# Recurrent rounds of an RWKV-7 layer on one Trainium2 core: the output gate's product moves to another place in TensorE's order, and the decay and in-context gates move ahead of two chunks of projection

## The chip, the cores and the metric

One core of a Trainium2 chip runs the whole model. The metric is the device time in microseconds of one execution; the median of the runs is compared.

## The reference, cut to what matters

The model has two layers over 512 tokens of width 1024: RWKV-7 time mixing and a SwiGLU feed-forward, then dilated attention and a second feed-forward. The change touches only the time mixing:

```python
w = -jax.nn.softplus(-(w0 + jnp.tanh(xw @ w1) @ w2)) - 0.5
decay = jnp.exp(-jnp.exp(w.astype(jnp.float32)))
a = jax.nn.sigmoid(a0 + (xa @ a1) @ a2)
g = jax.nn.sigmoid(xg @ g1) @ g2
...
y = rwkv7_scan(rh, decay.reshape(B, S, H, N), kh, vh, -kk, kk * ah)
...
out = ((y + bonus.reshape(B, S, D)) * g).astype(h.dtype) @ w_o
```

The scan is a recurrence over tokens with a 64 x 64 state for each of 16 heads. g only multiplies its finished, normalised output.

## The kernel before, in words

Everything is laid out features by tokens. The time mixing goes over head pairs `hp` 0 to 7 (128 features each) in one software pipeline of rounds `k` from -1 to 8, written out by hand for each engine in its own order. Engines meet only through semaphores. In round k TensorE inverts the chunk matrices of pair k (`off_diagonal` and `next_inverse`, levels 1 to 5), turns value, removal key, b and k of that pair to tokens first (`value_flip` and the other flips), solves, forms transitions and read-out, walks pair k-1's state through its eight chunks (`walk`), and prepares pair k+1 (`first_inverse`, `b_scores`, `k_scores`). Between these pieces stand the sixteen slots `project(k, step)`, each one chunk of 128 rows of the projections of later pairs (from round 5 on, of the output projection too).

Two kinds of product alternate on TensorE. The pieces of the recurrence are products on quarters of the array, 64 x 64, four at a time, and so are the slots whose step is in `QUARTERED` (0, 3, 4, 6, 7, 9 to 15) in rounds 0 to 7. The flips by 128 x 128 and the slots 1, 2, 5 and 8 use the whole array. Each float32 matmul stands in the trace as two records.

Banks 0 and 1 of PSUM are passed around among small uses in a fixed order of turns (`SIDE`); the next writer (`fill`) waits until the reader of the last turn has freed the bank (semaphore `bank0_free` or `bank1_free`).

The end of a round, on TensorE: `k_scores(k + 1)` fills banks 0 and 1, which VectorE masks and frees (line 1911); `readout(k)`; slot 14; `gates(k + 2)`, four 64 x 512 products into banks 0 (decay, w) and 1 (a), which ScalarE turns into sigmoids (line 1458, `side`) after its square of the key (line 1468); slot 15; and `output_gate(k - 1)`, two full products of 128 x 512 into bank 0, whose reader is `gated(k - 1)` on VectorE (line 1986). In rounds 6 and 7 there are no gates and slot 15 stands last. The next round begins with `key_norm_ready`, which waits for bank 1 to be freed by the sigmoid of a, and `off_diagonal(k + 1, 1)`.

The start of a round, on TensorE: `off_diagonal(k, 1)`, `walk` 1, slot 0, `next_inverse(k, 1)`, `walk` 2, `value_flip(k)`, slot 1, `off_diagonal(k, 2)`, `walk` 3, slot 2, the flips of removal key and b, `next_inverse(k, 2)`. VectorE's order there: `x_masked(k, 1)` (line 1926, the mask between `off_diagonal` and `next_inverse`), `key_norm`, `walk` 1 (line 1967), `keep_first_chunk(k - 1)` (line 1974, copies the first chunk of pair k-1 to the buffer that `gated` of pair k-2 reads), `keep_inverse(k, 1)` (line 1933), `walk` 2, `decay_sums(k + 1)` (line 1881, a scan), `x_masked(k, 2)` (line 1926 again), `walk` 3. The scan's sums go through GpSimd (line 2394) to ScalarE's exponentials (lines 1492 to 1495), which in ScalarE's order stand behind `keep_inverse(k, 2)` (line 1523).

SyncE issues the loads in its own order; `output_gate_weights(k + 1)` (line 525) waits there until `output_gate(k - 1)` is done, and later loads queue behind it. The wait of `output_early` for the gated pair c is `side_read(pe, 0, "g", c)`.

All matmuls are recorded at line 617 (`mm`) and all transposes at line 620 (`flip`).

Of the kernel before, what the change touches and what calls it, by code (L numbers as in the profile page):

```python
# [20 lines left out]
NHP = D // P  # L21
# [212 lines left out]
def trunk(nc, xT, stream, wo_last, lora_out, pvec, const, rel33, out):  # L234
    with ExitStack() as ctx:
# [159 lines left out]
        def each_iteration(uses):  # L395

            return [(name, k + ahead) for k in range(-2, NHP + 1) for name, ahead in uses
                    if 0 <= k + ahead < NHP]

        SIDE = {0: [("b_tr", 0), ("akv", 0), ("bonus", 1), ("var", -1),  # L400
                    ("first", 1), ("bsc", 1), ("ksc", 1), ("w", 2), ("g", -1)],
                1: [("kk", 1), ("v_tr", 0), ("a_tr", 0), ("k_tr", 0), ("first", 1), ("bsc", 1), ("ksc", 1),
                    ("a", 2)]}
# [211 lines left out]
        def _(pe):  # L615
# [167 lines left out]
            def half(off, e, n=CH):  # L783

                return f(off, n, CH * e, CH * (e + 1))
# [5 lines left out]
            def gates(hp):  # L791
                lw = O_LWA + hp % 2 * 2 * P
                pe.wait_ge(s[f"lwa_in{hp % 2}"], 16 * (hp // 2 + 1))
                fill(0, "w", hp)
                fill(1, "a", hp)
                to = lambda e, c: banks[e][CH * c:CH * (c + 1), :]
                weight = lambda e, c: half(lw + e * P + c * CH, e)
                mm(to(0, 0), weight(0, 0), half(O_TW, 0, S))
                mm(to(1, 1), weight(1, 1), half(O_TA, 1, S))
                mm(to(0, 1), weight(0, 1), half(O_TW, 0, S)).then_inc(s["w_ps"], 1)  # L800
                mm(to(1, 0), weight(1, 0), half(O_TA, 1, S)).then_inc(s["a_ps"], 1)
# [252 lines left out]
            for k in range(-1, NHP + 1):  # L1054
                here, after, before = 0 <= k < NHP, k + 1 < NHP, k >= 1
                if after:
                    key_norm_ready(k + 1)
                if here:
                    off_diagonal(k, 1, (lambda q, h: sum_beside(1, O_Q1, "kk_ps", q, h)) if after else None)
                elif after:  # L1060
                    head_sum(1, O_Q1, "kk_ps")
                if before:
                    walk(k - 1, 1)
                project(k, 0)
                if here:
                    next_inverse(k, 1)
                if before:
                    walk(k - 1, 2)
                if here:
                    value_flip(k)  # L1070
                project(k, 1)
                if here:
                    off_diagonal(k, 2)
                if before:
                    walk(k - 1, 3)
                project(k, 2)
                if here:
                    removal_flip(k)
                    b_flip(k)
                    next_inverse(k, 2)  # L1080
                if before:
                    walk(k - 1, 4)
                project(k, 3)
                if here:
                    a_k_v_ready(k)
                    off_diagonal(k, 3, lambda q, h: a_k_v_piece(k, q, h))
                if before:
                    walk(k - 1, 5)
                project(k, 4)
                if here:  # L1090
                    next_inverse(k, 3)
                    k_flip(k)
                project(k, 5)
                if before:
                    walk(k - 1, 6)
                if after:
                    bonus_ready(k + 1)
                if here:
                    off_diagonal(k, 4, (lambda q, h: sum_beside(0, O_Q1, "bonus_ps", q, h)) if after else None)
                elif after:  # L1100
                    head_sum(0, O_Q1, "bonus_ps")
                if before:
                    walk(k - 1, 7)
                project(k, 6)
                if here:
                    next_inverse(k, 4)
                project(k, 7)
                if before:
                    variance_ready(k - 1)
                if here:  # L1110
                    off_diagonal(k, 5, (lambda q, h: sum_beside(0, O_Y, "var_ps", q, h)) if before else None)
                elif before:
                    head_sum(0, O_Y, "var_ps")
                project(k, 8)
                if here:
                    next_inverse(k, 5)
                    project(k, 9)
                    solve(k)
                if after:
                    first_inverse(k + 1)  # L1120
                if not here:
                    project(k, 9)
                project(k, 10)
                if here:
                    transitions(k)
                project(k, 11)
                if after:
                    b_scores(k + 1)
                project(k, 12)
                project(k, 13)  # L1130
                if after:
                    k_scores(k + 1)
                if here:
                    readout(k)
                project(k, 14)
                if k + 2 < NHP:
                    gates(k + 2)
                    project(k, 15)
                if before:
                    output_gate(k - 1)  # L1140
                if k + 2 >= NHP:
                    project(k, 15)
# [630 lines left out]
        def _(dve):  # L1773
            V = nc.vector
            TT, STT, TS = V.tensor_tensor, V.scalar_tensor_tensor, V.tensor_scalar
            ahead = [0]
# [237 lines left out]
            for k in range(-1, NHP + 1):  # L2014
                here, after, before = 0 <= k < NHP, k + 1 < NHP, k >= 1
                if here:
                    x_masked(k, 1)
                if after:
                    key_norm(k + 1)
                if before:  # L2020
                    walk(k - 1, 1)
                    keep_first_chunk(k - 1)
                if here:
                    keep_inverse(k, 1)
                if before:
                    walk(k - 1, 2)
                if after:
                    decay_sums(k + 1)
                if here:
                    x_masked(k, 2)  # L2030
                if before:
                    walk(k - 1, 3)
                if here:
                    keep_inverse(k, 2)
                if before:
                    walk(k - 1, 4)
                if k == NHP:
                    partial(8)
                if after:
                    unit_key(k + 1)  # L2040
                if here:
                    x_masked(k, 3)
                if before:
                    walk(k - 1, 5)
                if k == NHP - 2:
                    partial(2)
                if k == NHP - 1:
                    partial(5)
                if k == NHP:
                    partial(9)  # L2050
                if after:
                    bonus_terms(k + 1)
                if here:
                    keep_inverse(k, 3)
                if before:
                    walk(k - 1, 6)
                if here:
                    x_masked(k, 4)
                if before:
                    add_states(k - 1)  # L2060
                if after:
                    bonus(k + 1)
                if here:
                    keep_inverse(k, 4)
                if here:
                    x_masked(k, 5)
                    add_far(proj_of_value(k + 2), vin(k + 2))
                    keep_inverse(k, 5)
                    if k == NHP - 2:
                        partial(3)  # L2070
                    keep_solution(k)
                if after:
                    first_masks(k + 1)
                if k == NHP - 1:
                    partial(6)
                if here:
                    transitions(k)
                if k == NHP - 3:
                    partial(0)
                if after:  # L2080
                    score_masks(k + 1, "bsc", O_BU)
                if after:
                    score_masks(k + 1, "ksc", O_KU)
                if here:
                    readout(k)
                if k == NHP - 3:
                    partial(1)
                if k == NHP - 2:
                    partial(4)
                if here:  # L2090
                    add_far(proj_of_key(k + 3), O_KIN + (k + 3) % 2 * S)
                if before:
                    gated(k - 1)
                if k == NHP - 1:
                    partial(7)
# [443 lines left out]
```

## Time and profile before

| | us |
|---|---|
| median of 3 runs | 1768.14 |
| lowest, highest | 1767.28, 1769.16 |
| the profiled execution | 1769.3 |
| its span, first to last instruction | 1767.4 |
| TensorE busy in it | 1740.9 |
| VectorE, ScalarE, GpSimd busy | 898.5, 740.8, 210.5 |

The rounds run from about 130 us to 470 us of the span. Busy time is the union of an engine's instructions. A TensorE record's end is modelled and lies about 0.2 us beyond the point at which the next product can start, so that consecutive records overlap and a short wait doesn't show as idle time of PE; the starts of matmuls and of weight loads (PEld) show it.

### The profile page before, as it was taken

What the parts mean: (1) busy time and instruction counts of PE and PEld (TensorE: products, weight loads), DVE (VectorE), ACT (ScalarE), POOL (GpSimd) and SP (SyncE); (2) the same over time, 40 slices, a digit from 0 to 9 for tenths busy, and PEclk for the clock granted to TensorE, in tenths of its full rate; (3) what the DMA queues carried; (4) which work ended last, traced back from release to release, by engine and by line L of the source; (5) the groups of instructions that cost most, each with busy time, mean ns of one, the idle gap of its engine ahead of it and who ended that gap; (6) DMA issues with size and microseconds to landing.
All of it is one profiled execution on the core that took longest, in us unless ns stands there. A gap on an engine that the chain in (4) does not pass through costs nothing.

```text
span 1767.4 us, 35886 instructions
## 1 busy us (share of the span) xinstructions
PE 1740.9 (99%) x15388; PEld 1351.3 (76%) x15388; DVE 898.5 (51%) x1559; ACT 740.8 (42%) x1285; POOL 210.5 (12%) x180
## 2 busy tenths in 40 slices
PE   7999999999999999999999999999999999999999
PEld 2746666666478888888888888888888888888887
DVE  6825555555554444333555656655656544444321
ACT  6434444442342222222565665565665532222211
POOL 0033444431200000000111111111110000000000
PEclk9999999999999999999999999999999999999999
DMA  3321111122134444433322222222222223333322
GB/s 122 106 65 45 34 33 33 30 66 66 61 123 131 131 131 133 146 100 96 99 86 91 84 81 75 85 83 84 84 84 72 73 95 96 98 100 100 96 95 96
DMA packets 59173, 155.00 MB, mean 88 GB/s; under 512 B 7223, under 2 KB 24167, under 8 KB 59016
## 3 DMA queue, kind: packets, MB, share of 16 engines
q1 hardware_dynamic: 58920, 152.63, 27.8%
q8 instruction: 123, 2.02, 0.5%
q14 instruction: 34, 0.28, 0.1%
q10 hardware_dynamic: 96, 0.07, 0.0%
HBM read 150.51 MB, written 11.61 MB: 92 GB/s over the span
## 4 chain that ended last, share of the span: by engine, by line
PE 95%; DVE 2%; ACT 1%; issue 1%; DMA 1%; POOL 1%; SPq 0%; ACTq 0%; DVEq 0%; POOLq 0%
PE bank L617 92%; PE bank L620 3%; DVE r L2105 0%; DMA f<-xT 0%; DVE f L2118 0%; DMA f<-const 0%; ACT r L1367 0%; DMA f<-stream 0%; DVE r L1783 0%; DVE f L1807 0%; DVE f L1835 0%; DVE r L1844 0%; DVE f L2004 0%; POOL f L2388 0%; ACT f L1458 0%
## 5 line engine op out<-in xcount | busy, mean ns | idle before, releaser
L617 PE MATMUL bank<-r 128*128 128x512 f32 x5424 | 1252.9, 391 | 1.3 <-DVE r L1783 0.8
L617 PEld LDWEIGHTS bank<-r 128*128 128x128 f32 x5424 | 1013.0, 188 | 219.5 <-issue 7.0
L617 PE MATMUL bank<-f 64*64 64x64 f32 (+6 forms) x9532 | 457.7, 279 | 22.0 <-ACT f L1390 4.7
L1783 DVE TENSOR_TENSOR r<-f,r 128x1024 fp32r<-128x1024 f32 x222 | 281.9, 1270 | 363.4 <-ACT r L1367 363.4
L617 PEld LDWEIGHTS bank<-f 64*64 64x64 f32 (+3 forms) x9532 | 290.3, 139 | 182.2 <-issue 113.6
L1367 ACT ACTIVATE r<-f 128x1024 fp32r<-128x1024 f32 x222 | 232.4, 1048 | 146.3 <-PE bank L617 141.2
L2482 POOL TENSOR_TENSOR r<-f,r 128x512 fp32r<-128x512 f32 x48 | 63.9, 1331 | 784.0 <-ACT r L1671 784.0
L1650 ACT ACTIVATE r<-f 128x512 fp32r<-128x512 f32 x44 | 27.8, 632 | 214.7 <-DVE f L2149 214.7
L2179 DVE TENSOR_TENSOR f<-bank,f 128x512 f32<-128x512 f32 x72 | 56.0, 777 | 80.7 <-PE bank L617 78.1
L1682 ACT ACTIVATE f<-bank,f 128x512 f32<-128x512 f32 x48 | 33.0, 688 | 103.8 <-PE bank L617 103.1
L1647 ACT ACTIVATE f<-f 128x512 f32<-128x512 f32 x44 | 27.8, 632 | 110.5 <-DVE f L2137 110.5
L2142 DVE TENSOR_TENSOR f<-bank,f 128x512 f32<-128x512 f32 x44 | 30.4, 691 | 76.3 <-PE bank L617 76.3
L1695 ACT ACTIVATE f<-f 128x256 f32<-128x256 f32 (+1 forms) x128 | 61.7, 483 | 12.5 <-DVE f L2229 12.4
L620 PEld LDWEIGHTS bank<-f 128*128 128x128 f32 x432 | 49.8, 140 | 10.7 <-issue 4.7
L620 PE MATMUL bank<-f 128*128 128x128 f32 x432 | 57.5, 274 | 0.0
L1523 ACT ACTIVATE f<-bank 128x512 f32<-128x512 f32 (+1 forms) x40 | 23.8, 596 | 67.2 <-PE bank L617 67.0
L2219 DVE CUSTOM_DVE_ANT_0 f<-bank,f 128x256 f32<-128x256 f32 (+1 forms) x128 | 45.0, 403 | 12.5 <-PE bank L617 11.6
L2196 DVE SCALAR_TENSOR_TENSOR f<-f 128x512 f32<-128x512 f32 x32 | 37.4, 1168 | 25.3 <-ACT f L1684 25.3
L1926 DVE TENSOR_TENSOR f<-bank,f 128x512 f32<-128x512 f32 x40 | 27.7, 691 | 44.2 <-PE bank L617 44.2
L2137 DVE TENSOR_TENSOR f<-bank,f 128x512 f32<-128x512 f32 x44 | 30.4, 691 | 33.2 <-PE bank L617 27.4
L1686 ACT ACTIVATE f<-bank 128x512 f32<-128x512 f32 x24 | 14.3, 597 | 75.2 <-PE bank L620 75.2
L1933 DVE COPY f<-bank 128x512 f32<-128x512 f32 (+1 forms) x40 | 27.6, 689 | 31.6 <-PE bank L617 31.1
(119 smaller groups left out, 934.2 us busy)
## 6 DMA issues: line engine op xcount, KB each, us to landing
f<-stream SPq DMA_DIRECT2D x246, 512.0 KB, 3.6
bias_copies<-bias_rows SPq DMA_DIRECT2D x48, 192.0 KB, 3.7
f<-xT SPq DMA_DIRECT2D x16, 256.0 KB, 4.5
f<-lora_out SPq DMA_DIRECT2D x16, 128.0 KB, 2.8
f<-bias_copies SPq DMA_DIRECT2D x64, 32.0 KB, 2.4
f<-bias_copies SPq DMA_DIRECT2D x32, 64.0 KB, 2.2
outT<-f SPq DMA_DIRECT2D x8, 256.0 KB, 4.4
f<-const SPq DMA_DIRECT2D x1, 576.0 KB, 3.8
```

The costliest lines, as they stand in the source:

```text
L617: return nc.tensor.matmul(out, lhsT, rhs, start=start, stop=stop, skip_group_check=True)
L620: return nc.tensor.transpose(out, in_, con(C_ID))
L1367: A(r(hi_at(q), 1024), f(O_RAW + p % RAW * 1024, 1024), ACT.Copy)\
L1682: free(A(f(O_QS), banks[4][:, :], ACT.Ln, bias=kol(K_EPS), scale=1.0 / HD), 4)
L1695: A(tile, tile, ACT.Exp, bias=f(sm + 8 + n, 1), accum_out=f(sm + 16 + n, 1))\
L1783: TT(r(lo_at(q), 1024), f(O_RAW + panel_of(q) % RAW * 1024, 1024), rf(hi_at(q), 1024), ALU.subtract).then_inc(s["w_lo"], 1)
L2137: TT(f(O_FT + i % 2 * S), bank_of(t)[:, :], f(O_RSTD), ALU.mult)\
L2142: TT(f(O_FT + (4 + i % 2) * S), banks[(t + 1) % 2][:, :], f(O_RSTD), ALU.mult)\
L2179: TT(out, in0, in1, ALU.mult).then_inc(freed(t), 1)
L2196: STT(by_residue(to), bc(f(O_QR + n % 2 * S), (4, P), (1, 4)), gain, bc(f(O_QS), (4, P), (1, 4)), ALU.mult, ALU.mult).then_inc(s["qk_norm" ...
L2219: ins = V.tensor_tensor_reduce(out=f(O_P + h * 4 * S + n * 2 * P + first, w), in0=banks[b][:, e * 2 * P + first:(e + 1) * 2 * P], in1=f(O_ ...
L2482: TT(r(O_QL), f(O_QQ), rf(O_QH), ALU.subtract).then_inc(s["q_sq_lo"], 1)
```

## The change

`output_gate(hp)` of the pairs 0 to 5 (`gate_early`) leaves the end of round hp+1 and stands in round hp+2 behind slot 1, which follows the value's flip. Pairs 6 and 7 stay. Bank 0's order of turns follows. `gated(hp)` of these pairs goes, on VectorE, from the end of round hp+1 to round hp+2 behind `walk` 2, ahead of `keep_first_chunk` (which moves there in every round) and `decay_sums`. `gates(k + 2)` goes from between slots 14 and 15 to ahead of both, right behind the read-out. No instruction is added or taken away.

```diff
             return [(name, k + ahead) for k in range(-2, NHP + 1) for name, ahead in uses
-                    if 0 <= k + ahead < NHP]
-
-        SIDE = {0: [("b_tr", 0), ("akv", 0), ("bonus", 1), ("var", -1),
+                    if 0 <= k + ahead < NHP and (name != "g" or gate_early(k + ahead) == (ahead == -2))]
+
+        def gate_early(hp):
+            return hp < NHP - 2
+
+        SIDE = {0: [("g", -2), ("b_tr", 0), ("akv", 0), ("bonus", 1), ("var", -1),
                     ("first", 1), ("bsc", 1), ("ksc", 1), ("w", 2), ("g", -1)],
@@ TensorE
                 project(k, 1)
+                if k >= 2 and gate_early(k - 2):
+                    output_gate(k - 2)
                 if here:
                     off_diagonal(k, 2)
@@ TensorE
                     readout(k)
+                if k + 2 < NHP:
+                    gates(k + 2)
                 project(k, 14)
                 if k + 2 < NHP:
-                    gates(k + 2)
                     project(k, 15)
-                if before:
+                if before and not gate_early(k - 1):
                     output_gate(k - 1)
@@ VectorE
                     walk(k - 1, 1)
-                    keep_first_chunk(k - 1)
                 if here:
                     keep_inverse(k, 1)
                 if before:
                     walk(k - 1, 2)
+                if k >= 2 and gate_early(k - 2):
+                    gated(k - 2)
+                if before:
+                    keep_first_chunk(k - 1)
                 if after:
                     decay_sums(k + 1)
@@ VectorE
-                if before:
+                if before and not gate_early(k - 1):
                     gated(k - 1)
```

## Rows read from the trace of the kernel before

**Rows 1.** The page: busy time of TensorE, and the chain that ended last.

```profile
PE 1740.9 (99%) x15388; PEld 1351.3 (76%) x15388; DVE 898.5 (51%) x1559; ACT 740.8 (42%) x1285; POOL 210.5 (12%) x180
...
PE 95%; DVE 2%; ACT 1%; issue 1%; DMA 1%; POOL 1%; SPq 0%; ACTq 0%; DVEq 0%; POOLq 0%
```

**Rows 2.** PE's waits, 100 to 460 us: total, times, longest, in us.

```profile
PE bank L617 <- ACT f L1458: 2.3, 3, 1.4
PE bank L617 <- issue: 2.1, 7, 0.7
```

**Rows 3.** Timeline of weight loads, end of round 4: start, duration, idle before.

```profile
330.88 0.22 PEld L617 LDWEIGHTS bank<-f 64*64 64x64 f32 x4 [0.21 <-issue]
332.01 0.30 PEld L617 LDWEIGHTS bank<-f 128*128 128x128 f32 x2 [0.90 <-ACT f L1458]
332.54 0.19 PEld L617 LDWEIGHTS bank<-f 128*128 128x128 f32 x1 [0.24 <-issue]
...
333.92 0.21 PEld L617 LDWEIGHTS bank<-f 64*64 64x64 f32 x8 [0.76 <-issue]
```

**Rows 4.** Timeline of PE, then of weight loads, end of round 6.

```profile
412.15 3.62 PE L617 MATMUL bank<-f 64*64 64x512 f32 x16
...
413.19 0.30 PEld L617 LDWEIGHTS bank<-f 128*128 128x128 f32 x2 [0.81 <-issue]
...
415.10 0.21 PEld L617 LDWEIGHTS bank<-f 64*64 64x64 f32 x8 [0.76 <-issue]
```

**Rows 5.** Timelines of VectorE and ScalarE, end of round 4.

```profile
328.03 1.29 DVE L1911 TENSOR_TENSOR f<-bank,f 128x512 f32<-128x512 f32 x2 [1.31 <-PE bank L617]
...
331.27 1.26 ACT L1458 ACTIVATE f<-bank,f 128x512 f32<-128x512 f32 x2 [0.35 <-PE bank L617]
```

**Rows 6.** Timelines of weight loads and of VectorE, round -1 into round 0.

```profile
130.84 0.24 PEld L617 LDWEIGHTS bank<-f 64*64 64x64 f32 x8 [1.25 <-issue]
131.89 0.30 PEld L617 LDWEIGHTS bank<-f 128*128 128x128 f32 x2 [0.81 <-issue]
133.40 0.21 PEld L617 LDWEIGHTS bank<-f 64*64 64x64 f32 x8 [1.21 <-ACT f L1458]
...
129.44 1.29 DVE L1911 TENSOR_TENSOR f<-bank,f 128x512 f32<-128x512 f32 x2 [1.65 <-PE bank L617]
```

**Rows 7.** Timelines of PE and of ScalarE, round 0 into round 1.

```profile
171.06 1.09 PE L617 MATMUL bank<-f 64*64 64x64 f32 x22 [0.59 <-ACT f L1458]
...
169.74 1.26 ACT L1458 ACTIVATE f<-bank,f 128x512 f32<-128x512 f32 x2 [0.34 <-PE bank L617]
```

**Rows 8.** Timeline of weight loads in round 3: a pause inside the gates.

```profile
289.81 0.20 PEld L617 LDWEIGHTS bank<-f 64*64 64x64 f32 x8 [0.96 <-issue]
```

**Rows 9.** Timelines of weight loads and of VectorE at the new place, round 4.

```profile
339.38 0.31 PEld L617 LDWEIGHTS bank<-f 64*64 64x64 f32 x8 [0.76 <-issue]
...
342.45 0.27 PEld L617 LDWEIGHTS bank<-f 64*64 64x64 f32 x12 [0.17 <-issue]
...
334.09 0.69 DVE L1986 TENSOR_TENSOR f<-f,bank 128x512 f32<-128x512 f32 x1 [0.34 <-PE bank L617]
...
336.72 0.18 DVE L1974 COPY f<-f 128x64 f32<-128x64 f32 x1
...
338.11 1.21 DVE L1881 TENSOR_TENSOR_SCAN f<-f 128x512 f32<-128x512 f32 x1
340.58 0.69 DVE L1926 TENSOR_TENSOR f<-bank,f 128x512 f32<-128x512 f32 x1 [1.26 <-PE bank L617]
```

**Rows 10.** Timelines of GpSimd and of ScalarE, round 4: what follows the scan.

```profile
339.40 1.06 POOL L2394 TENSOR_TENSOR f<-f 128x512 f32<-128x512 f32 x1 [4.64 <-DVE f L1881]
...
344.18 0.21 ACT L1492 ACTIVATE f<-f 128x8 f32<-128x8 f32 x1
```

**Rows 11.** Timelines of SyncE's issues and of VectorE, rounds 5 to 6.

```profile
377.06 0.47 SPq L556 DMA_DIRECT2D f<-xT  x1
...
389.55 0.69 DVE L2004 TENSOR_TENSOR f<-bank,f 128x512 f32<-128x512 f32 x1 [0.34 <-PE bank L617]
```

## The prediction

> **What bounds the kernel now.** I read the page first. TensorE is busy for 99% of the span and makes 95% of the chain that ended last [rows 1]. So the only time to be had is TensorE's own: waits, and what it loses between products. In the waits of the whole stretch of the rounds, the sigmoids of the gates (line 1458) hold PE for 2.3 us in three places, 1.4 of it before the rounds, and nameless short waits add 2.1 us [rows 2]. That is the pot of visible idle time. Then I went to single rounds, in the timeline of weight loads, because PE's busy time hides waits under 0.2 us: a load's start is the moment at which the next product could begin. Times below are of the profiled execution before; round 4 stands for the rounds 1 to 5, which have gates and a moved product.
>
> **What a full product costs between quartered ones.** Four quarter-array records take 0.43 us together, the distance of two neighbouring groups of loads, and so does one record of a full 128 x 512 product. The output gate has four records, 4 x 0.43 = 1.72 us. In round 6, where no wait stands before it, the last group of slot 14 starts at 412.58 (the row begins at 412.15 with the one before) and is through at 413.01; the gate starts at 413.19 and slot 15 at 415.10 [rows 4]. From 413.01 to 415.10 are 2.09 us, so 0.38 us more than the records themselves: about 0.18 on the way in, 0.11 between the first two records (332.01 to 332.54 is 0.53, not 0.43) and 0.09 on the way out [rows 3, 4]. In its new place it follows slot 1, a full product, and precedes `off_diagonal`, quartered, so that slot 1 already pays for both turns. There I count 4 x 0.43 = 1.72 us and nothing more. The Trainium skill states the same as a rule (TensorEngine Tiling (Array Packing), Key Properties: changing the tiling mode drains the engine), while its page TensorE: Matmul & The Clock Gate (Step-by-step) says in general that the drain of a product overlaps the fill of the next; by the first round 6 gives its 0.38 us, by the second nothing, and by this trace the first holds.
>
> **Round 6** (pair 5, no gates there): 2.09 - 1.72 = 0.38 us gained.
>
> **End of rounds 1 to 5.** Three things change. (a) The gates come straight behind the read-out and need both banks free from the masks of `k_scores`. In round 4 VectorE ends them at 328.03 + 1.29 = 329.32 [rows 5]. The lag from such an end to the product is seen in round -1: 130.73 to the weight load at 130.84, and the product 0.03 later [rows 6]. So the gates start at about 329.46. Slot 14 started at 329.17 before (four groups of 0.43 before 330.88, where slot 15 starts [rows 3]); TensorE stands for 0.3 us where it stood for none. (b) Gates, slot 14 and slot 15 are six groups, 2.58 us, through at 332.04. (c) The next round's first act is to wait for bank 1, freed by the sigmoid of a. Before, that ended at 331.27 + 1.26 = 332.53 [rows 5], and the output gate's product covered it. The two sigmoids had an idle time of 0.35 ahead of them, for PE [rows 5]; with the gates 0.57 us earlier this goes, and with the usual 0.10 by which an operation of ScalarE starts before the end of the one before, they end at 332.08. The next round can start at 332.13, where 333.92 was [rows 3]. Gain 1.79, less 1.72 for the product in its new place: 0.07 to 0.08 us. The cover that hid the sigmoid is spent, and a third of the gain goes into the wait for the masks. The same working gives 0.09, 0.15, 0.18 and 0.25 in the rounds 2, 1, 3 and 5, where the product was held up longer by the sigmoid of w, or a pause on TensorE held the whole end back (below). Together 0.75 us.
>
> **Round 0** has gates but no output gate before them, so the wait for a lies open: 0.59 us of idle PE [rows 7]. Here too ScalarE's 0.34 us of idle time and 0.10 of overlap go, and the wait shrinks: 0.45 us gained.
>
> **Round -1** has no read-out between `k_scores` and the gates. They wait for the masks until 130.84 either way [rows 6], slot 14 (full, 0.86 us) just moves from ahead of the wait to behind it. Before, the round ended at 133.40, after an idle time for a; now gates, 14 and 15 follow each other and it ends at 131.89 + 0.53 + 2 x 0.43 + 0.52 = 133.80. 0.40 us lost.
>
> **VectorE at the new place.** `gated` waits there for the product, and the copy of the first chunk, the scan and `x_masked(k, 2)` queue behind it. Call T the start of `off_diagonal(k, 2)`, 339.38 in round 4 [rows 9]. The gate's result came to VectorE 0.17 us after the next weight load (333.92 to 334.09) [rows 3, 9]. So: gated T+0.17, copy T+0.89 (it also waits for gated's signal), scan T+1.0, mask T+2.13 to T+2.82. Before, the mask ran from T+1.20 (340.58), and `next_inverse(k, 2)`, which waits for it, started at T+3.07 (342.45) [rows 9]. With a lag of 0.05 to 0.15 for the signal, 0.1 to 0.2 us are left. Cost nothing, but this is the thinnest cover of the change; it holds in rounds 2 to 6 (round 7 has no scan). `walk` 3 on VectorE ends at T+3.0, its user starts at about T+4. The scan's sums reach GpSimd at T+2.3 instead of T, and it is done at T+3.4, against ScalarE's exponentials at T+4.8, which stand behind `keep_inverse(k, 2)` anyway [rows 10]: nothing.
>
> **SyncE.** `output_gate_weights` waits for `output_gate(k - 1)` and so comes some 5.5 us later, and the loads behind it with it. The nearest is the load of x (line 556) at 377.06 in round 5, needed by `partial(2)` at 389.55 [rows 11]: at 382.6 it still has 7 us. Nothing. The freed bank 0 for b's flip comes at T+0.86, its user at about T+2.5. VectorE's place at the end of the round was idle before and after gated, so nothing is gained from its leaving.
>
> **Sum.** 0.75 + 0.38 + 0.45 - 0.40 = 1.2 us less. The profiled execution took 1769.3 (span 1767.4), the median of the runs is 1768.14; the feed-forward and attention behind the rounds hang on TensorE, so 1.2 us pass through: **1766.9 us**. Its own range by the thin terms, 1766.0 to 1768.2.
>
> **Rivals.** (A) The new waits aren't there: the masks are ended in time and bank 1 is free, as if VectorE and ScalarE were 0.3 us quicker. Then rounds 1 to 5 give round 6's 0.38 and the 0.09 by which w held the product (332.01 against 331.74 + 0.18), 2.35 together, and the whole gain is 2.8 us: 1765.3. Against it stand the rows of line 1911. (B) Slower: VectorE's chain behind the product outlasts `off_diagonal`, slots and flips. It decides at a start of `x_masked(k, 2)` of about T+2.25; every 0.1 us beyond costs 0.1 us in each of five rounds. If the 0.1 to 0.2 us of cover are missed by 0.5 us, the loss is 2.5 us and the result 1769.4; the bound, if the whole delay of 0.93 us (T+2.13 against T+1.20) were open, is 4.7 us: 1771.6. For it: four operations in a row with a semaphore between two of them. Against: all durations are constant. (C) The sigmoids don't move, since ScalarE waits for more than w's product (the scan and GpSimd's key of the pair before). The next round then starts at 332.58, the rounds 1 to 5 lose 0.38 each, round 0 gains nothing: 1.9 us lost, 1770.0. Against: the idle time before them is put down to PE. (D) Pauses without a cause in the trace: in round 3 the gates' loads stop for 0.96 us [rows 8], in round 1 for about 0.8. TensorE's instructions change places; a pause may fall into one of the new waits (up to 1.8 us won) or a new one may appear (1 us each): 1765 to 1769. The Trainium skill states that TensorE's instructions come in lines of 16 KB, 256 instructions, with 128 KB held (Advanced Engine Details and Errata, ISA Cache); if these pauses are its misses, they stay where they are in the order; no row here shows their cause.
>
> **How the numbers follow.** Forecast 0.60, A 0.14, B 0.12, C 0.05, D 0.09. A measurement of this kernel can tell about 0.2%, 3.5 us, from no change. Faster by more (below 1764.6) needs A and the pauses together: 0.06. Slower by more (above 1771.7) needs B at its bound, or B and D: 0.06. The rest, 0.88, is within. The range takes A at its low side and B at a half-microsecond miss at its high side, with some tenths for the scatter of the runs (1.9 us between lowest and highest): 1764.9 to 1769.7.
>
> **What would show it.** In the profile after: two weight-load gaps less at each round's end and none more behind slot 1; gates starting 0.14 us after the end of line 1911; an idle PE for line 1458 of about 0.1 us at the start of rounds 2 to 6 and of 0.1 to 0.2 in round 1; no idle PE or PEld for line 1926 longer than before; in round 0 a later start by 0.4. The prediction is wrong if `x_masked(k, 2)` is what `next_inverse(k, 2)` waits for, if ScalarE's sigmoids start no earlier against the read-out, or if the moved product takes more than 1.72 us behind slot 1.

## The result, and the profile after

The changed kernel took 1771.09 us (median of 20 runs, 1769.74 to 1772.34) against 1768.56 us before (20 runs, 1767.08 to 1769.76): a ratio of 1.0015, 95% interval 1.0008 to 1.0021. It is 2.5 us slower where 1.2 us faster was forecast, and it lies outside the range given. Here and below, differences in us are of the medians, against runs of the kernel before on the same chip; the ratios and their intervals are estimated from all runs and can differ from them by some tenths of a us.

The page of the changed kernel, and then PE's waits between 100 and 460 us (who waited for whom, total, times, longest):

```profile
span 1770.0 us, 35886 instructions
...
PE 1739.4 (98%) x15388; PEld 1353.5 (76%) x15388; DVE 898.4 (51%) x1559; ACT 741.0 (42%) x1285; POOL 210.4 (12%) x180
```

```profile
PE bank L620 <- DVE f L2012: 3.6, 3, 1.7
PE bank L620 <- issue: 2.8, 5, 0.8
PE bank L620 <- DVE f L1917: 1.5, 1, 1.5
PE bank L620 <- ACT f L1464: 1.4, 1, 1.4
...
PE bank L620 <- DVE f L1999: 1.0, 2, 0.5
```

Two more rows of the same view of the kernel before belong beside these:

```profile
PE bank L617 <- DVE f L2006: 1.6, 1, 1.6
...
PE bank L617 <- DVE f L1911: 0.4, 1, 0.4
```

TensorE is busy 1.5 us less than before [rows 1], which is about what six times the 0.25 us found below for two changes between quartered and full products would give, and still ends 2.6 us later. The waits for the sigmoids (line 1458 before, 1464 now) fell from 2.3 to 1.4 us [rows 2], and waits for three lines of VectorE grew. Line 2012 (2006 before) is the second of the two adds of `partial`: 1.6 us in one place before (round 5, `partial(0)`, which the change doesn't touch), 3.6 in three now. Line 1999 is `add_far`: no row before, 1.0 us now. Line 1917 (1911 before) is the masks of the scores: 0.4 before, 1.5 now. The last was forecast, the other two were not.

The largest is at the end of round 6. PE's timeline there, the changed kernel:

```profile
412.19 1.37 PE L620 MATMUL bank<-f 64*64 64x64 f32 x28
415.26 1.32 PE L620 MATMUL bank<-f 64*64 64x512 f32 x16 [1.70 <-DVE f L2012]
```

VectorE's timeline of the same stretch, the changed kernel:

```profile
411.35 1.29 DVE L1917 TENSOR_TENSOR f<-bank,f 128x512 f32<-128x512 f32 x2 [1.30 <-PE bank L620]
412.74 0.84 DVE L1966 TENSOR_TENSOR f<-bank,f 128x256 f32<-128x256 f32 x2
413.70 0.69 DVE L2010 TENSOR_TENSOR f<-bank,f 128x512 f32<-128x512 f32 x1
414.42 0.69 DVE L2012 TENSOR_TENSOR f<-bank,f 128x512 f32<-128x512 f32 x1
```

And the same two lines of VectorE in the kernel before, which stood as 2004 and 2006 there:

```profile
413.40 0.69 DVE L2004 TENSOR_TENSOR f<-bank,f 128x512 f32<-128x512 f32 x1
414.13 0.69 DVE L2006 TENSOR_TENSOR f<-bank,f 128x512 f32<-128x512 f32 x1
```

Slot 14 of round 6 ends one partial sum of the output projection (`CLOSED` group 4), slot 15 opens the next in the same banks. Between them VectorE has to add both banks to x: `partial(4)`. Before, the adds ended at 413.40 + 0.72 + 0.69 = 414.82, and pair 5's product ran from 413.19 to 415.10 [rows 4]. It covered them to 0.3 us. Now nothing stands there; the second add ends at 415.11 and slot 15 starts at 415.26.

At the start of the rounds 1 to 4 it is the same pattern, smaller, with the key's projection. Round 2, PE, ScalarE, VectorE of the changed kernel, each from its timeline:

```profile
212.26 1.45 PE L620 MATMUL bank<-f 64*64 64x512 f32 x33 [0.52 <-DVE f L1999]
```

```profile
210.80 0.60 ACT L1574 ACTIVATE f<-bank 128x512 f32<-128x512 f32 x1 [0.90 <-PE bank L620]
```

```profile
211.43 0.69 DVE L1999 TENSOR_TENSOR f<-bank,f 128x512 f32<-128x512 f32 x1 [3.30 <-ACT f L1574]
```

Slot 15 ends a projection, ScalarE copies one half (`keep_projected_key`), VectorE adds the other (`add_far`), and slot 0, quartered, may write the far bank only after that: 210.80 to 212.12, then 0.15 for the signal. The product used to run during this chain.

The ends of the rounds came out as worked out. The weight loads of round 4's end and of the new place:

```profile
329.14 0.18 PEld L620 LDWEIGHTS bank<-f 64*64 64x64 f32 x4 [0.25 <-issue]
...
331.55 1.68 PEld L620 LDWEIGHTS bank<-f 64*64 64x64 f32 x52 [0.94 <-ACT f L1464]
...
336.62 0.19 PEld L620 LDWEIGHTS bank<-f 128*128 128x128 f32 x1 [0.24 <-issue]
337.05 0.19 PEld L620 LDWEIGHTS bank<-f 128*128 128x128 f32 x1 [0.24 <-issue]
337.48 0.19 PEld L620 LDWEIGHTS bank<-f 128*128 128x128 f32 x1 [0.24 <-issue]
337.91 0.19 PEld L620 LDWEIGHTS bank<-f 128*128 128x128 f32 x1 [0.24 <-issue]
338.86 1.44 PEld L620 LDWEIGHTS bank<-f 64*64 64x64 f32 x42 [0.76 <-issue]
...
341.92 1.20 PEld L620 LDWEIGHTS bank<-f 64*64 64x64 f32 x70 [0.17 <-DVE f L1932]
```

The round starts with the sigmoid of a (line 1464), 0.94 us without a weight load; behind slot 1 the full records follow every 0.43 us. VectorE behind the moved product, to hold against [rows 9]:

```profile
339.02 0.69 DVE L1992 TENSOR_TENSOR f<-f,bank 128x512 f32<-128x512 f32 x1 [3.02 <-issue]
339.81 0.20 DVE L1980 COPY f<-f 128x64 f32<-128x64 f32 x1
339.92 1.22 DVE L1887 TENSOR_TENSOR_SCAN f<-f 128x512 f32<-128x512 f32 x1
341.06 0.67 DVE L1932 TENSOR_TENSOR f<-bank,f 128x512 f32<-128x512 f32 x1
```

With T = 338.86, the start of `off_diagonal(k, 2)`, the mask runs from T+2.20 to T+2.87 (forecast: 2.13 to 2.82), and `next_inverse(k, 2)` loads at T+3.06 (before: T+3.07). The thin cover held.

A ruler for what follows: the start of `x_masked(k, 1)`, the first mask of a round (line 1926 before, 1932 after), less its start in the kernel before, in us; plus is later. The same is done below with the later masks of a round, `x_masked(k, 2)` to `x_masked(k, 5)`. It shows in which stretch time is won or lost.

| profile | round 0 | 1 | 2 | 3 | 4 | 5 | 6 | 7 | 7, fifth mask |
|---|---|---|---|---|---|---|---|---|---|
| changed | +0.89 | +0.46 | -0.93 | -1.41 | -2.17 | -2.37 | -2.04 | +0.16 | +2.59 |
| pair 5 stays | +0.64 | +0.21 | -0.88 | -1.52 | -2.45 | -2.63 | -2.61 | -0.47 | -0.56 |
| pair 5 alone | +0.20 | +0.25 | +0.73 | +0.70 | -0.11 | +0.15 | -0.86 | -0.99 | +1.17 |

From round 2 on, in the two upper rows, a minus includes the product taken out of the round's end that comes back in the next round. In these three profiles 0.2 to 0.5 us of an offset lie before the rounds, in work that no edit touches. The ruler still holds the pauses of TensorE told of in the last section: in the kernel before, 0.33 us each between the first two masks of the rounds 2 and 4.

### The profile page after: what moved, and what is told of

Same layout as the page of the kernel before. It is cut to its first block, busy times and chain, and to the rows that moved or that the text cites. A ratio compares the mean times of both kernels' runs of the same rounds, so it can differ in the third digit from the quotient of the medians.

```text
span 1770.0 us, 35886 instructions
## 1 busy us (share of the span) xinstructions
PE 1739.4 (98%) x15388; PEld 1353.5 (76%) x15388; DVE 898.4 (51%) x1559; ACT 741.0 (42%) x1285; POOL 210.4 (12%) x180
## 4 chain that ended last, share of the span: by engine, by line
PE 95%; DVE 2%; ACT 1%; issue 1%; DMA 1%; POOL 1%; SPq 0%; ACTq 0%; DVEq 0%; POOLq 0%
PE bank L620 92%; PE bank L623 3%; DMA f<-xT 0%; DVE r L2114 0%; DMA f<-const 0%; DMA f<-stream 0%; ACT r L1373 0%; DVE r L1789 0%; DVE f L1813 0%; DVE f L1841 0%; DVE f L2127 0%; DVE f L2010 0%; DVE f L1999 0%; DVE f L2012 0%; ACT f L1574 0%
```

## Experiments

Theory **lost cover**: the product at the end of a round was what hid VectorE's adds between two users of the far and near banks; its new place hides nothing that was open. Rivals: **the gates** ahead of both slots cost the time by their wait for the masks; **the mask** behind the moved product is late; **pauses** of TensorE without a named cause. Each diff is against the changed kernel, but for the gates alone, which is against the kernel before. The first four kernels have 11 runs each, against 33 runs before with a median of 1767.87 us.

**Pair 5's product stays in round 6.**

```diff
         def gate_early(hp):
-            return hp < NHP - 2
+            return hp < NHP - 3
```

> The changed kernel, but pair 5's output-gate product stays in round 6 between slots 14 and 15 (and its gated product on VectorE at that round's end); pairs 0 to 4 move as in the change. Theory 'lost cover': in the changed kernel slot 15 of round 6 waits 1.70 us for VectorE's two adds of partial(4), and the product comes on top in round 7. With it back, the wait for those adds at that place is gone, round 7 is shorter by 1.8 us, and the time is 1.8 us under the changed kernel's, about 1769.3. Rival 'pauses': the loss is in nameless stops of TensorE that change with any shift of its instructions; no set place, and the difference can be anything from -1 to +1 us. Rival 'mask behind the product' (VectorE's queue in rounds 2 to 6): four of five rounds unchanged, so at most 0.2 of the loss returns, 1770.6 or more.

1768.29 us, 0.4 us over before (ratio 1.0001, 0.9992 to 1.0009). Of the 2.5 us, 2.1 are gone with one product. At slot 15 of round 6 no idle time is left; the ruler gains 0.1 us in round 7 where the changed kernel loses 2.4. If the mask behind the moved product were the cause, most of the loss would have stayed, and so with the gates, which are unchanged here.

**Only pair 5's product moves.**

```diff
         def gate_early(hp):
-            return hp < NHP - 2
+            return hp == NHP - 3
...
-                if k + 2 < NHP:
-                    gates(k + 2)
                 project(k, 14)
                 if k + 2 < NHP:
+                    gates(k + 2)
                     project(k, 15)
```

> The kernel before with only pair 5's product moved from round 6 to round 7 behind slot 1 (bank turns and gated with it, the first chunk's copy behind walk 2); gates and the other seven products stay. Lost cover: slot 15 of round 6 now waits about 1.7 us for partial(4), the product costs its 1.72 to 1.85 again in round 7: 1.8 us over before, 1770.4. The prediction on record for this part alone: 0.38 us under before, 1768.2. Pauses: no set place, -1 to +1 us.

1770.50 us, 2.6 us over before (1.0012, 1.0003 to 1.0021). One product (with its `gated`, and the first chunk's copy behind `walk` 2) gives the whole loss again. PE's timeline at slot 15 of round 6 shows the wait to the hundredth:

```profile
414.11 1.38 PE L620 MATMUL bank<-f 64*64 64x512 f32 x18 [1.70 <-DVE f L2011]
```

The ruler splits it: taking the product out of round 6 gives 0.13 us (-0.86 to -0.99), putting it behind slot 1 in round 7 costs 1.72 us (-0.99 to +0.73 at the second mask), just the 4 x 0.43 of the prediction. The rest, 0.4 us by the fifth mask, is a pause without a wait, at matmul record 8282. It stood there, 0.3 to 1.0 us long, in all six profiles of kernels with pair 5's product behind slot 1 of round 7 (the changed kernel's both among them) and in none of the other six, so it may belong to the price of this move; no run tests that. The term of 2.09 us in the prediction's round 6 was 0.13.

**The gates stay between the slots, all six products move.**

```diff
-                if k + 2 < NHP:
-                    gates(k + 2)
                 project(k, 14)
                 if k + 2 < NHP:
+                    gates(k + 2)
                     project(k, 15)
```

> The changed kernel, but gates(k + 2) stands between slots 14 and 15 as before; the six products move as in the change. Lost cover: the sigmoid of a is free 0.45 us later and nothing covers it, so rounds 2 to 6 start 0.45 us later each and show idle time for line ScalarE 'side' at their start; in return the waits for the key's far half at slot 0 shrink (0.15 to 0.5 us now). Round 0 loses its 0.43, round -1 gives back 0.40. Together 1 to 2 us slower than the changed kernel, 1772.6. Rival: that gates ahead of both slots are what costs (they wait for the masks): 1 to 2 us faster than the changed kernel, 1769.6.

1771.40 us, 3.5 us over before (1.0020, 1.0011 to 1.0028), some 1 us more than the changed kernel against its own before. PE's waits for the sigmoids rise from the changed kernel's 1.4 us in one place, and those for `add_far` (line 1999) are gone. This kernel between 100 and 460 us:

```profile
PE bank L620 <- ACT f L1463: 5.3, 8, 1.4
PE bank L620 <- DVE f L2011: 3.3, 2, 1.7
```

Rounds 1 to 6 each start with 0.57 to 0.60 us of idle time for the sigmoid of a. By the medians the early gates are the part of the change that helps once the products have gone. The intervals of the two kernels overlap, so the 1 us is not shown by itself; that the early gates are the loss is refuted by both kernels that move or keep them alone.

**The gates alone go ahead, all products stay.**

```diff
+                if k + 2 < NHP:
+                    gates(k + 2)
                 project(k, 14)
                 if k + 2 < NHP:
-                    gates(k + 2)
                     project(k, 15)
```

> The kernel before with only gates(k + 2) ahead of slots 14 and 15; all eight products stay at the ends of rounds. Lost cover: the products still cover VectorE and ScalarE at every round's end, so no wait for adds at slot 0 in rounds 2 to 6 nor at slot 15 of round 6. Left are the waits for the masks (0.2 us in rounds 1 to 5), plus 0.40 in round -1, minus 0.15 at the start of round 1: 1.0 us over the kernel before, 1769.5 (0.5 to 1.2 over). Rival, that the gates' place is the loss: 2.5 us over before, 1771.1.

1768.01 us, 0.1 us over before (1.0000, 0.9991 to 1.0009); 1.0 was expected, which lies within the interval; why the median shows less is open. What decides is the waits: the one for `add_far` appears in round 1 (0.14 us), where no product stands, and nowhere else, and at slot 15 of round 6 there is none. With the products in place, the early gates open no wait for VectorE's adds.

The next four kernels have 11 runs each, with the kernel before at 1767.42 us in 33 runs.

**A filler in round 6.** Pair 5's product a second time, with its result never read.

```diff
                 if before and not gate_early(k - 1):
                     output_gate(k - 1)
+                if k == NHP - 2:
+                    fill(0, "g", NHP - 3)
+                    for j in range(2):
+                        mm(banks[0][:, :], f(O_LWG + (NHP - 3) % 2 * 2 * P + j * P, P), f(O_TG + j * S), j == 0, j == 1)
                 if k + 2 >= NHP:
                     project(k, 15)
```

> The changed kernel with one extra output-gate product (same operands as pair 5's, into bank 0, never read, overwritten in round 7) between slots 14 and 15 of round 6. Lost cover: TensorE stands there 1.7 us for partial(4) anyway, so 1.9 us more work there costs 0.0 to 0.3 us: 1771.1 to 1771.4, with the idle time for line 'partial' at slot 15 gone. Rival (the time goes elsewhere, into the moved product itself or into pauses): the filler costs its full 1.9 to 2.1 us: 1773.1.

1769.11 us, 1.7 us over its before (1.0013, 1.0004 to 1.0022), where the changed kernel is 2.5 over its own. 1.9 us of work on the engine that bounds the kernel cost nothing by the medians, and at their full price the kernel would be 4.4 us over, beyond the interval (0.7 to 3.9 us). Eight of the 11 runs lie at 1768.5 to 1769.4 us, the profiled one among them, and three at 1771.2 to 1772.2; what sets the three apart is open. Weight loads at that place, then VectorE's second add:

```profile
410.68 0.30 PEld L620 LDWEIGHTS bank<-f 128*128 128x128 f32 x2 [0.81 <-issue]
411.21 0.19 PEld L620 LDWEIGHTS bank<-f 128*128 128x128 f32 x1 [0.24 <-issue]
411.64 0.19 PEld L620 LDWEIGHTS bank<-f 128*128 128x128 f32 x1 [0.24 <-issue]
412.59 0.21 PEld L620 LDWEIGHTS bank<-f 64*64 64x64 f32 x8 [0.76 <-issue]
```

```profile
411.61 0.69 DVE L2016 TENSOR_TENSOR f<-bank,f 128x512 f32<-128x512 f32 x1
```

The filler runs from 410.68 to 412.59, the adds end at 412.30. Slot 15 starts 0.29 us after the add, 0.15 later than where it only waited.

**Slot 14 ahead of the read-out in round 6**, and `partial(4)` ahead of it on VectorE: other cover for the same adds.

```diff
+                if k == NHP - 2:
+                    project(k, 14)
                 if here:
                     readout(k)
                 if k + 2 < NHP:
                     gates(k + 2)
-                project(k, 14)
+                if k != NHP - 2:
+                    project(k, 14)
@@ VectorE
+                if k == NHP - 2:
+                    partial(4)
                 if here:
                     readout(k)
                 if k == NHP - 3:
                     partial(1)
-                if k == NHP - 2:
-                    partial(4)
```

> The changed kernel with slot 14 of round 6 ahead of the read-out, and partial(4) ahead of the read-out on VectorE, so that the read-out's products (1.45 us) cover the adds. Lost cover: the wait at slot 15 of round 6 falls from 1.70 to about 0.4 us and the time by 1.4 us: 1769.6. Rival: the order of the work there doesn't matter, same as the changed kernel, 1771.1.

1768.00 us, 0.6 us over its before (1.0005, 0.9997 to 1.0014), so about 1.9 us under the changed kernel by the two differences. PE's waits for `partial`, this kernel:

```profile
PE bank L620 <- DVE f L2015: 2.4, 3, 1.6
```

The total falls from 3.6 to 2.4 us, and the wait at slot 15 of round 6 from 1.70 to 0.55. So three kernels agree: with the old cover back or with other cover for the adds, wait and time shrink together, and other work put into the wait costs next to nothing.

**The products ahead of slot 0**, where the far half is waited for.

```diff
                 if before:
                     walk(k - 1, 1)
+                if k >= 2 and gate_early(k - 2):
+                    output_gate(k - 2)
                 project(k, 0)
...
                 project(k, 1)
-                if k >= 2 and gate_early(k - 2):
-                    output_gate(k - 2)
```

> The changed kernel with the six products ahead of slot 0 (behind walk 1), not behind slot 1. Lost cover: the product stands where VectorE's add of the key's far half is waited for, so the waits at slot 0 in rounds 2 to 6 (0.5, 0.15, 0.5, 0.1 and 0.3 us visible) are gone, worth 0.2 to 0.3 us a round; but it stands between quartered products again and pays 0.38 us each. Slot 15 of round 6 waits as before for partial(4). Together 1.0 us slower than the changed kernel, 1772.1. If changing between full and quartered products were free, 1.2 us faster, 1769.9.

1768.71 us, 1.3 us over its before (1.0007, 0.9998 to 1.0015); 1.0 us more than the changed kernel was expected, and it is 1.2 less. What was forecast of the waits holds: for `add_far` PE waits in no round but round 1. The product costs 1.97 us there by the ruler (rounds 3 and 5, first to second mask), against 2.0 (round 3) and 1.84 (round 5) for product and wait in the changed kernel, taken there to the third mask. The price of two more changes between full and quartered products was set too high (0.38; 0.25 is 1.97 less 1.72), so the two places cost nearly the same; that explains no loss of 1.0, but not the 1.2 by which it is faster, and this stays open. The profile of this kernel has none of the pauses below over 0.15 us; whether that is its order or its run is open, and its profiled execution, 1766.38 us, was the fastest of its 11.

**Pairs 4 and 5 stay, and slot 14 stays ahead of the gates in round -1.**

```diff
         def gate_early(hp):
-            return hp < NHP - 2
+            return hp < NHP - 4
...
-                if k + 2 < NHP:
+                if 0 <= k < NHP - 2:
                     gates(k + 2)
                 project(k, 14)
+                if k < 0:
+                    gates(k + 2)
```

> The changed kernel with pairs 4 and 5 left at the ends of rounds 5 and 6 (pairs 0 to 3 move), and in round -1 slot 14 ahead of the gates as before. Lost cover: none of the waits for partial sums is open, round -1 gives back its 0.4 us; against the kernel with pair 5 alone left in place 0.4 us faster, so equal to the kernel before within 0.3 us, 1767.9 on the chip of the last runs. The prediction on record would have the moved products gain: 0.8 us under before.

1766.36 us, 1.1 us under its before (0.9997, 0.9988 to 1.0005). That could be scatter, so it ran again beside the changed kernel (11 runs each, 21 runs before, median 1767.23):

> The changed kernel itself, on one chip with the next one, to have both against the same runs of before, and a second profile of it. Lost cover: the waits for VectorE are the same to 0.05 us (1.70 at slot 15 of round 6, 0.3 at the start of round 6, 0.5 or less at slot 0 in rounds 1 to 5), since they come from durations that don't vary; 2.5 us over before. The nameless pauses of TensorE stand at the same places in its order as in the other profiles, or at fewer of them, and differ in size.

> The kernel with pairs 4 and 5 left in place and slot 14 ahead of the gates in round -1, a second time, beside the changed kernel on one chip. Lost cover: 2.5 to 3.5 us faster than the changed kernel and 0 to 1 us faster than before. If its 1.1 us under before was scatter: equal to before within 0.3 us.

The changed kernel: 1769.69 us, 2.5 us over (1.0015, 1.0006 to 1.0024). The mended one: 1766.68 us, 0.6 us under (0.9997, 0.9988 to 1.0006). On one chip 3.0 us lie between them, and the mended one isn't told apart from before. In the changed kernel's second profile the waits repeat: 1.70 at slot 15 of round 6, 0.31 at the start of round 6, 0.15, 0.49, 0.15, 0.51 and 0.15 at slot 0 of the rounds 1 to 5.

## Why the prediction was wrong

**Round 6** is the step that failed: "2.09 - 1.72 = 0.38 us gained". The 2.09 us were read from weight loads on TensorE alone, as if what stood between slots 14 and 15 could be taken out. `partial(4)` on VectorE ran under it. Out came 0.13 us, and 1.96 us of the term were a wait in the making, 1.70 of it visible. With 1.72 us for the product in round 7 that is 1.6 us lost in place of 0.4 gained, 2 us of the 3.7 between forecast and result; leaving this one product in place gave back 2.1. A row of the kernel before had shown what an uncovered `partial` costs: the 1.6 us for line 2006, the longest wait of the rounds, which the prediction's "pot of visible idle time" left out.

**End of rounds 1 to 5**: the start of the round at 332.13, for ScalarE's sigmoid, was right in its mechanism (by the ruler 1.82 us from round 4's fifth mask, -0.55, to round 5's first, -2.37; 1.79 forecast). What the step missed comes later, at slot 0: the chain of ScalarE's copy and `add_far` behind slot 15 stands nowhere in the prediction. It costs 0.15 to 0.52 us visibly at slot 0 of the rounds 1 to 4 and, as `partial(1)`, 0.32 in round 6. From the first mask to the third, putting the product back cost 2.0, 1.84 and 2.0 us in the rounds 3, 5 and 6, not 1.72 (in 2 and 4 it was 1.62, where the kernel before had its pauses of 0.33). "Together 0.75 us" gained was nothing by the medians: the kernel in which pair 5 stays, which has this part whole (and the rounds 0 and -1, forecast to cancel), is 0.4 us over before. That is some 1.2 us more of the 3.7; its interval of 1.4 us under to 1.6 over doesn't fix the size. The remaining half microsecond isn't told apart from scatter and the pause of round 7.

**Round 0** shrank by 0.43 us (+0.89 to +0.46; forecast 0.45), of which `add_far` took back 0.28 at slot 0 of round 1. **Round -1** ended 0.41 us later against the start of the rounds (forecast 0.40): the wait for the masks grew to 1.50 us, with slot 14 behind it. [rows 6] had both.

**What a full product costs**: 4 x 0.43 behind slot 1 was measured as 1.72. Between quartered products it is 1.97 by the ruler, so the two changes between full and quartered cost 0.25 us over the stretch, not the 0.38 read at the place itself.

**VectorE at the new place** and **SyncE** held: the mask started 0.07 us later than worked out and was in time, and no wait for a load appeared.

**Rivals**: none of the four named the mechanism. B had the right sign with the wrong place, and its wait never came; that the result lies close to its bound of 1771.6 is chance. A's condition (no waits at the ends) failed at line 1917, as forecast. C was refuted: the sigmoids did start earlier, and the run with the gates back in place shows what later ones cost. D is real, but its sum over the rounds was the same before and after in the first two profiles; only the pause of round 7 goes with the change, see below.

## What to carry to other kernels

On an engine without idle time, each piece of work is also a cover. Before moving one, list what the other engines do between its start and its end, and which of the mover's later waits ends in that stretch: in a profile of the old order these waits have no row at that place, since they are met (the same operation may have one where it isn't covered, as line 2006 had in round 5), so they must be looked for in the code (every wait behind the gap) and priced by the rows of the other engines. And a release followed through one engine (ScalarE's copy) has to be followed to the last one before the waiting product (VectorE's add).

## What the runs showed of the hardware

A met wait costs nothing, an unmet one costs more than its end. From the end of an operation on VectorE to the product that waited for it lie 54 to 56 ns at the walks, where the trace has one semaphore waited for, and 144 to 147 ns at gates, slot 0 and slot 15, where it has two or three, in each of the twelve profiles; for ScalarE's sigmoid and `off_diagonal`, again one semaphore, it is 51 to 53 ns. That the number of semaphores is the reason fits every one of these waits, but no run changed it alone.

TensorE pauses for 0.15 to 1.0 us without a wait, nearly always at the same few places of its order. The last matmul record before the pause, counted from 0, is number 2734, 3492, 4501, 6644, 7273 or 8282, each in two to seven of the twelve profiles, however the edits had shifted the time; a few others stood in one or two. The kernel with the filler has four matmul records more ahead of number 8282, and it pauses at 8282 all the same: the place is a count, not a piece of the work. The steps between the numbers are 758, 1009, 2143, 629 and 1009 records, each within two records of a whole multiple of 126 (6, 8, 17, 5 and 8 times). Number 6644 in the changed kernel and in the one with the gates alone, PE's timeline:

```profile
363.27 1.11 PE L620 MATMUL bank<-f 64*64 64x64 f32 x31 [0.77 <-issue]
```

```profile
362.07 1.60 PE L617 MATMUL bank<-f 64*64 64x64 f32 x43 [0.29 <-issue]
```

Most come and go from profile to profile: over the rounds they add up to 2.5 us before and 2.5 after, to 1.1 in the changed kernel's second profile, to some 0.2 in the one with the products ahead of slot 0. Two go with the order: 8282 as told above, and 7273, which stood in all seven profiles in which pair 4's product moves (0.1 us in the one with the products ahead of slot 0, 0.4 to 0.7 in the others) and in none of the five in which it doesn't. The latter costs 0.2 us at most by the ruler: the kernel before has a wait for VectorE of 0.40 us shortly behind that place, which is gone or shorter where the pause stands. That is as much as the effect studied, which is why two profiles can't be subtracted here without the ruler, and why the comparisons rest on medians. A fixed count and equal steps are what a supply of instructions in blocks would give; no run tested that.
